# VectorE makes half of the B products of the state-space stage

### What is the reference?

```python
def ssm_mixer(u, h0_re, h0_im, lam_re, lam_im, b_re, b_im, c_re, c_im, d_skip, log_step, w_glu, b_glu):
    ...
    mag = jnp.exp(lr * step)
    ar, ai = mag * jnp.cos(li * step), mag * jnp.sin(li * step)
    ...
    bbr = fr[..., None] * br - fi[..., None] * bi
    bbi = fr[..., None] * bi + fi[..., None] * br
    bur = jnp.einsum('blgc,gpc->blgp', ug, bbr)
    bui = jnp.einsum('blgc,gpc->blgp', ug, bbi)
    ...
    pr, pi_, hr, hi = jax.vmap(scan_one, in_axes=(None, None, 0, 0))(a_r, a_i, bur, bui)
    ...
    yc = (jnp.einsum('blgp,gcp->blgc', hr, c_re.astype(f32))
          - jnp.einsum('blgp,gcp->blgc', hi, c_im.astype(f32)))
    y = yc.reshape(bt, L, D_MODEL) + d_skip.astype(f32) * uf
    g = jax.nn.gelu(y)
    out = g * jax.nn.sigmoid(g @ w_glu.astype(f32) + b_glu.astype(f32))
```

### Which lines change?

For batches 1 to 3 GpSimd makes only the first half of QB (pairs 0 to 3). VectorE makes the second half (pairs 4 to 7), behind CA of the batch before and ahead of that batch's states, when Q of the batch before has been copied. TensorE waits for both halves before it turns Q.

```diff
@@ pool_qb @@
-                L.did(g.tensor_tensor(QBi[:, g4], QBi[:, g4], t, ALU.add), "qb_ready" if q else None)
+                L.did(g.tensor_tensor(QBi[:, g4], QBi[:, g4], t, ALU.add), "qb_ready" if q == parts[-1] else None)
+
+        def v_qb(L, k):
+
+            t = tB[:, 0:512].rearrange("p (g s c) -> p g s c", g=4, s=CH)
+            g4, G4 = slice(4, 8), slice(BG * k + 4, BG * k + 8)
+            B = [Bb[:, i, G4].unsqueeze(2).to_broadcast([P, 4, CH, GC]) for i in range(2)]
+            R = [arev[:, i, :, G4].rearrange("p t g -> p g t").unsqueeze(3).to_broadcast([P, 4, CH, GC])
+                 for i in range(2)]
+            landed(L.e, ("Q", k - 1, 3))
+            L.tt(QBr[:, g4], R[0], B[0], ALU.mult)
+            L.tt(t, R[1], B[1], ALU.mult, dep=False)
+            L.tt(QBr[:, g4], QBr[:, g4], t, ALU.subtract)
+            L.tt(QBi[:, g4], R[0], B[1], ALU.mult, dep=False)
+            L.tt(t, R[1], B[0], ALU.mult)
+            L.tt(QBi[:, g4], QBi[:, g4], t, ALU.add, sem="qb_second")
@@ pe_uq @@
             pe.wait_ge(S("qb_ready"), k + 1)
+            if k > 0:
+                pe.wait_ge(S("qb_second"), k)
@@ GpSimd's program @@
             for k in range(1, NB):
-                pool_qb(L, k)
+                pool_qb(L, k, (0,))
                 pool_skip(L, k)
@@ VectorE's program @@
             for k in range(NB):
                 v_ca(L, k)
+                if k + 1 < NB:
+                    v_qb(L, k + 1)
                 v_states(L, k)
```

### What does the profiler show before the change?

How to read it: one execution, slowest core, us unless ns; L and a number is a source line. 1 busy time by engine, 2 the same in 40 slices (tenths; PEclk the granted TensorE clock), 3 DMA queues, 4 the chain that set the end, 5 groups by cost and what they waited for, 6 DMA issues and landing times.

```text
span 2037.9 us, 35253 instructions
## 1 busy us (share of the span) xinstructions
PE 1872.0 (92%) x14950; PEld 1726.8 (85%) x14950; DVE 1026.7 (50%) x1708; ACT 723.5 (36%) x1185; POOL 165.2 (8%) x212
## 2 busy tenths in 40 slices
PE   5886999898999999999999988888887999999998
PEld 5776988867999999998999986635874999999998
DVE  6999423653633345326888338622564443334422
ACT  5244333332433334224444337521432343333311
POOL 2353000000000000002000100330000000000000
PEclk8998999998999999999999999989998999999999
DMA  7363246242433322221223321695243243333221
GB/s 185 106 106 61 72 133 239 84 145 100 108 91 95 82 82 86 86 78 43 83 67 108 102 75 53 202 282 189 70 156 126 58 109 94 91 82 98 86 86 45
DMA packets 222000, 216.05 MB, mean 106 GB/s; under 512 B 21612, under 2 KB 205240, under 8 KB 219832
## 3 DMA queue, kind: packets, MB, share of 16 engines
q1 hardware_dynamic: 203768, 140.65, 24.4%
q0 software_dynamic: 17120, 70.13, 10.5%
q10 hardware_dynamic: 992, 3.54, 0.5%
HBM read 198.26 MB, written 11.83 MB: 103 GB/s over the span
## 4 chain that ended last, share of the span: by engine, by line
PE 60%; DVE 9%; DMA 4%; ACT 2%; issue 1%; POOL 0%; DVEq 0%; ACTq 0%; SPq 0%; POOLq 0%
PE ps L1659 49%; PE ps L2468 3%; DVE arena L654 2%; DMA arena<-in_cache_swa_v_dram 2%; PE ps L1393 1%; DMA arena<-in_cache_mem_v_dram 1%; DVE arena L2710 1%; ACT arena L2740 1%; DMA arena<-in_cache_swa_k_dram 1%; DVE ring_r L2387 1%; PE ps L2869 1%; PE ps L2457 1%; PE ps L1973 1%; PE ps L2804 1%; PE ps L2409 1%
## 5 line engine op out<-in xcount | busy, mean ns | idle before, releaser
L1659 PE MATMUL ps<-h_ffn_r,w_parts_r 128*128 128x272 f32 x3328 | 557.3, 288 | 1.5 <-DVE w_parts_r L1652 1.5
L1659 PEld LDWEIGHTS ps<-h_ffn_r,w_parts_r 128*128 128x128 f32 x3328 | 469.9, 188 | 2.0 <-DVE w_parts_r L1652 1.9
L1659 PE MATMUL ps<-h_lo_r,w_parts_r 128*128 128x272 f32 x1920 | 379.9, 288 | 0.9 <-DVE act_lo_r L1751 0.9
L1659 PEld LDWEIGHTS ps<-h_lo_r,w_parts_r 128*128 128x128 f32 x1920 | 295.0, 188 | 1.3 <-DVE act_lo_r L1751 1.3
L1646 ACT ACTIVATE w_parts_r<-ring 128x2048 fp32r<-128x2048 f32 (+1 forms) x76 | 128.5, 1691 | 343.1 <-PE ps L1659 343.0
L1767 DVE TENSOR_TENSOR arena<-ps,rstd 128x272 f32<-128x272 f32 (+1 forms) x176 | 69.1, 435 | 286.5 <-PE ps L1659 286.5
L1652 DVE TENSOR_TENSOR w_parts_r<-ring,w_parts_r 128x2048 fp32r<-128x2048 f32 (+1 forms) x76 | 152.9, 2011 | 119.6 <-ACT w_parts_r L1646 119.0
L1659 PE MATMUL ps<-act_lo_r,w_parts_r 128*128 128x272 f32 x704 | 145.2, 288 | 0.0
L632 DVE TENSOR_TENSOR arena<-arena 128x32 f32<-128x32 f32 (+7 forms) x216 | 129.9, 614 | 21.5 <-ACT arena L2068 14.8
L1659 PE MATMUL ps<-h_hi_r,ring_r 128*128 128x272 f32 x640 | 134.8, 292 | 0.0
L654 DVE RECIPROCAL arena<-arena 128x544 f32<-128x544 f32 (+3 forms) x42 | 115.6, 2753 | 11.9 <-ACT arena L2058 7.6
(11 more groups left out here) (411 smaller groups left out, 3355.2 us busy)
## 6 DMA issues: line engine op xcount, KB each, us to landing
ring<-in_ffn_w_in_dram SPq DMA_DIRECT2D x88, 512.0 KB, 5.1
ring<-in_ffn_w_out_dram SPq DMA_DIRECT2D x16, 1408.0 KB, 6.4
ring<-in_attn_w_qkv_dram SPq DMA_DIRECT2D x18, 1024.0 KB, 5.1
ring<-in_mem_w_kv_dram SPq DMA_DIRECT2D x16, 1024.0 KB, 5.4
arena<-in_cache_mem_k_dram POOLq DMA_DIRECT2D x16, 1024.0 KB, 8.6
arena<-in_cache_mem_v_dram POOLq DMA_DIRECT2D x16, 1024.0 KB, 5.5
ring<-in_mem_w_q_dram SPq DMA_DIRECT2D x8, 1024.0 KB, 5.1
ring<-in_mem_w_o_dram SPq DMA_DIRECT2D x8, 1024.0 KB, 5.3
```

Source lines behind the costliest of these rows:

```text
L1659: last = [t.matmul(outs[h], wp[:, k, cs], x[:, half(h)], start=start and n == 0, stop=stop and n == 2) for h in range(2)]
```

### How long did it take before?

| | before |
|---|---|
| time, median of 3 runs | 2043.34 us (2042.89 to 2047.72) |
| the profiled execution: its time, its span | 2039.73 us, 2037.9 us |
| mean granted TensorE clock | 0.966 of full speed |
| TensorE busy | 1872.0 us (92%) |
| VectorE busy | 1026.7 us (50%) |
| ScalarE busy | 723.5 us (36%) |
| GpSimd busy | 165.2 us (8%) |

### Did it help?

The edit hardly moved the run time (+0.40%).

The changed kernel took 2053.63 us (median of 16 runs) against 2046.34 us for the kernel before (median of 16 runs). The ratio is 1.0040, with a 95% interval of 1.0029 to 1.0051: slower by 6 to 10 us. The forecast of 2046.8 us was made from a first median of 2043.34 us of three runs, 3 us lower.

A forecast was written before the change was run, and what follows sets the result against it. VectorE was taken to bound the stage. Added products less undisturbed savings (+6.3), waits for taps removed (-4.0) and the skip product (+1.2) gave +3.5 us, all on the path to the last Y: 2046.8 us, range 2039 to 2052.

The forecast's parts named there:

- VectorE bounds the stage: From batch 0's first product (95.40 us) to batch 3's end (200.45 us) VectorE hardly idles; Y products wait for its states.
- The price of the products at the disturbed rate: Six added VectorE products per batch, started together with GpSimd's half: 1.47 us each, 8.8 us a batch.
- The undisturbed rest of a batch: VectorE's other work per batch without GpSimd beside it: 13.2 us, from batch 3's 15.2 us less about 2.0 of waits.
- 6.3 us: Cost over three batches: 8.8 + 13.2 = 22.0 against 19.9 us, +2.1 us a batch.
- GpSimd's small skip product: It now falls into VectorE's scans; put at about 1 us in all, +1.2 in the sum.
- The step that failed: With Q ready earlier, Y, W and K follow sooner and most of VectorE's waits for taps go: -4.0 us.
- The rival named in the forecast: Waits for taps stay: slower by 7.5 us, at 2050.8 us; slower by over 0.3% had chance 0.24.

### Why was the prediction wrong?

The forecast was +3.5 us, no clear difference. The ratio of the two kernels gives +6 to +10 us, their medians (2046.34 and 2053.63 us) lie 7.3 us apart, and the stage is 7.9 us longer in the profile.

**Main cause.** VectorE has hardly any idle time to give in this stage (it was busy for 96.6 of 105.05 us before), and the six products it was given each batch run at half speed, because GpSimd makes its half at the same moment. Beside GpSimd six took 8.41 us, 1.40 us each. When GpSimd began only after them, and nothing else was changed, they took 4.07 us, the stage became 7.3 us shorter and the kernel was as fast as before (ratio 1.0007, 0.9989 to 1.0024). With all twelve products of a batch on VectorE they took 8.18 us. So with both started together, the half left to GpSimd spared VectorE nothing: running it cost VectorE as much as making it.

The Trainium skill, page SBUF — State Buffer, section Who interferes with whom, says that a VectorE instruction with two SBUF inputs contends with a GpSimd instruction that reads SBUF. The traces agree: 1.40 against 0.68 us for products with both inputs in SBUF, and 1.80 us for four with one input in PSUM, with GpSimd at work or not.

**Step by step.**

- That VectorE bounds the stage was right: 25.65 us of products were added to three batches, 18.1 us came back, and the stage grew by 7.9 us. In the profiled executions this lateness is still there 1000 us later (7.6 us). In the whole time it is less certain: with all products on VectorE the stage was 7.5 us longer, but the ratio only 1.0014 (1.0000 to 1.0028), and this is not explained.
- The price of the products at the disturbed rate, 8.8 us a batch, was right (8.55 us). The undisturbed rest of a batch, put at 13.2 us without waits for taps, measured 13.7 to 14.3 us with waits of 0.4 to 0.9 us. Per batch that makes 2.4, 2.5 and 2.7 us more, 7.6 us in three batches. The forecast had 6.3 us, plus 1.2 us for GpSimd's small skip product, which now falls into the second scan (1.58 in place of 1.20 us, 1.1 us in three batches).
- The step that failed is the one that took 4.0 us off: with Q (the B products, turned by TensorE) ready earlier, TensorE's next work would follow sooner, that is Y (the output of the batch before), W (the chunks' inputs) and K (the taps), and most of VectorE's 4.0 us of waits for taps should go. They rose to 5.0 us.
- Part of this term was wrong by the forecast's own rows, whatever Q does. The 6.3 us already compare batches without waits for taps, 22.0 and 19.9 us; the trace of batch 0 has no such wait. Only the 2.1 us of batch 3, and the 0.4 us by which batch 1 took longer than batch 0 before, were left to be gained: 2.5 us. With all waits gone the sum is 6.3 - 2.5 + 1.2 = +5.0 us.
- The rest failed because Q did not come sooner. GpSimd and VectorE had the products of batch 1 ready at 105.73 us, in place of 113.72 us before, but TensorE began Q at 118.00 us, in place of 113.78 us. It no longer waited for GpSimd before Q (11.2 us in the stage before), but waited 17.9 us in K for the PSUM banks of W, which VectorE gives back only behind the new products; U, Q and Y stand behind K in TensorE's order. Counted from the last state of the batch before, Q began 1.5, 3.0 and 1.5 us ahead of it before; after, 0.5 us ahead, 1.1 us behind and 0.2 us ahead. Y began 2.0, 0.1 and 1.9 us behind that state before, and 1.3, 2.8 and 2.6 us after. The forecast followed the data of Q and left out the banks.
- Of the 5.0 us of waits, 2.1 us lie in batches 0 to 2, where the second half of K came late. There it also ran 1.3 us or more longer, because TensorE's granted clock was 0.50 to 0.57 after the wait for the banks, and 1.00 before. The other 2.9 us lie in batch 3, which has no new products; its K follows Y of batch 2. Neither part was tried apart.
- With the products moved behind VectorE's reads of W, K's waits for the banks fell to 0.2 us, yet the kernel was no faster (ratio 1.0053, 1.0030 to 1.0075): then the products held up the taps, and with them K's banks. That W's banks held the second half of K is shown; that freeing them would have given the 4.0 us is not, and no order tried here gave it. With GpSimd begun after VectorE's products, 2.9 us of waits for taps remained and 3.0 us for W came up.
- The rival named in the forecast, that the waits stay and the kernel is 7.5 us slower, is near what happened. That its figure comes so close is in part luck: it left out the 2.1 us of waits in batches 0 to 2, and was too high by about as much in smaller terms (the products by 0.7 us). The forecast gave slower by over 0.3% a chance of 0.24, which was too little.
- Of the 6.8 us between the forecast of 2046.8 us and the measured 2053.63 us, 3.0 us are not the change's: the first three runs of the kernel before had a median of 2043.34 us, its 16 runs one of 2046.34 us. The other 3.8 us are about the size of the step above.

### What carries over to other kernels?

Work that VectorE takes over from GpSimd is priced by what GpSimd does in the same moment: while both read two tensors in SBUF, a VectorE product took 1.40 in place of 0.68 us here, and starting the two halves together gave the whole gain away. Look for a place for GpSimd beside VectorE's operations on PSUM instead: here that order alone was worth 7.3 us of the stage. Before counting on an earlier result to remove a wait, follow the buffers as well as the data: whatever is put ahead of an engine's reads of PSUM also delays the next user of those banks. And when a sum takes waits off, check that the terms before it have not left them out already.

### What was not expected of the hardware?

Side by side the two engines took less than the sum of their times. Six VectorE products and six of GpSimd, started together, ended in 105.73 - 96.23 = 9.5 us, 1.6 us for a pair. VectorE's six took 4.07 us with GpSimd idle, and GpSimd's six took 106.76 - 98.76 = 8.0 us when begun behind them, which is 12.1 us together. The 8.0 us are an upper figure, since GpSimd's last operations ran beside VectorE's two sums; an estimate for its six undisturbed, from the first four of these (1.10 to 1.27 us, 0.08 us apart), is 7.3 us, and 11.4 us together. So part of each operation still overlaps.
